# Residual adds and squares of two projections kept in SBUF instead of PSUM

### What is the reference?

```python
def rms_norm(x, g):
    xf = x.astype(jnp.float32)
    y = xf * lax.rsqrt(jnp.mean(xf * xf, axis=-1, keepdims=True) + RMS_EPS)
    return (y * g.astype(jnp.float32)).astype(x.dtype)
...
    mixed = jnp.concatenate([rms_norm(fox_o.reshape(B, T, FOX_WIDTH), g_fox_out),
                             rms_norm(mla_o.reshape(B, T, MLA_WIDTH), g_mla_out)], axis=-1)
    x = x + mixed @ w_o
    q = (rms_norm(x, g_mem) @ w_mq).reshape(B, T, MEM_HEADS, MEM_HEAD_DIM)
    s = jnp.einsum("bqhd,bmhd->bhqm", q, mem_k).astype(jnp.float32) * MEM_SCALE
    p = jax.nn.softmax(s, axis=-1).astype(mem_v.dtype)
    o = jnp.einsum("bhqm,bmhd->bqhd", p, mem_v).reshape(B, T, MEM_WIDTH)
    x = x + o @ w_mo
    hf = rms_norm(x, g_ffn)
    x = x + (jax.nn.silu(hf @ w_gate) * (hf @ w_up)) @ w_down
```

### What was edited?

In the w_o stage the product of bank pair and norm factor goes to `evt`, a tile in SBUF, and the residual add reads it there. In both stages the squares go to `tmp2`, a pair of tiles in SBUF, and the sum of squares reads them there. TensorE's waits for a bank pair then go by the multiplication (`s_wmt`) or, in the w_mo stage, by the residual add (`r_x`), and no longer by the sum of squares (`r_acc`).

```diff
-                    pe.wait_ge(r_acc, m - 3) if m > 3 else pe.wait_ge(r_sq, 1)
+                    pe.wait_ge(s_wmt, m - 2)
...
-            pe.wait_ge(r_acc, 6)
+            pe.wait_ge(s_wmt, 7)
             query(0, 0, 8, lambda k: pe.wait_ge(r_lo, k + 1))
...
-            pe.wait_ge(r_acc, 7)
+            pe.wait_ge(s_wmt, 8)
             query(1, 0, 8)
...
-                    pe.wait_ge(r_acc, 7 + m - 4) if m > 4 else pe.wait_ge(r_sq, 9)
+                    pe.wait_ge(r_x, 8 + m - 3)
...
-                pe.wait_ge(r_acc, 7 + (4, 5, 7, 6)[c])
+                pe.wait_ge(r_x, 8 + (5, 6, 8, 7)[c])
...
-                    activation(two(PAIR_WOM[m]), halves(xa[:, m, :]), ACT.Square).then_inc(r_sq, 1)
+                    activation(tmp2[:, m % 2, :], xa[:, m, :], ACT.Square).then_inc(r_sq, 1)
...
-                    activation(two(PAIR_MO[m]), halves(xb[:, m, :]), ACT.Square).then_inc(r_sq, 1)
+                    activation(tmp2[:, m % 2, :], xb[:, m, :], ACT.Square).then_inc(r_sq, 1)
...
-            def square_sum(m, at, count, pair):
+            def square_sum(m, at, count):
 
                 dve.wait_ge(r_sq, at + m + 1)
                 need(dve, r_acc, count + m - 1)
-                v.tensor_tensor(halves(sqacc[:, 0:T]), halves(sqacc[:, 0:T]), two(pair), ALU.add).then_inc(r_acc, 1)
+                v.tensor_tensor(sqacc[:, 0:T], sqacc[:, 0:T], tmp2[:, m % 2, :], ALU.add).then_inc(r_acc, 1)
...
-                v.tensor_tensor(two(PAIR_WOM[m]), two(PAIR_WOM[m]), halves(rstd[:, :]), ALU.mult).then_inc(s_wmt, 1)
+                v.tensor_tensor(halves(evt[:, :]), two(PAIR_WOM[m]), halves(rstd[:, :]), ALU.mult).then_inc(s_wmt, 1)
                 dve.wait_ge(s_wmt, m + 1)
-                v.tensor_tensor(halves(xa[:, m, :]), halves(xa[:, m, :]), two(PAIR_WOM[m]), ALU.add).then_inc(r_x, 1)
+                v.tensor_tensor(xa[:, m, :], xa[:, m, :], evt[:, :], ALU.add).then_inc(r_x, 1)
```

More of the change, by code:

```diff
@@ L1822, in _ @@
                 if m >= 2:
-                    square_sum(m - 1, 0, 0, PAIR_WOM[m - 1])
-            square_sum(7, 0, 0, PAIR_WOM[7])
+                    square_sum(m - 1, 0, 0)
+            square_sum(7, 0, 0)
             for m in range(4, 8):
@@ L1896, in _ @@
                 if m >= 2:
-                    square_sum(m - 1, 8, 7, PAIR_MO[m - 1])
+                    square_sum(m - 1, 8, 7)
             low3(7)
-            square_sum(7, 8, 7, PAIR_MO[7])
+            square_sum(7, 8, 7)
             def t_sum(n, a, b):
```

### What does the profiler show before the change?

One profiled execution on the slowest core, in us unless ns is written; L12 is line 12 of the kernel. 1 busy time (PEld: TensorE's weight loads), 2 busy tenths in 40 slices (PEclk: granted clock), 3 DMA queues, 4 the chain that ended last, 5 costly groups with the idle time before them and its releaser, 6 DMA issues.

```text
span 879.4 us, 16075 instructions
## 1 busy us (share of the span) xinstructions
PE 841.9 (96%) x5933; PEld 781.7 (89%) x5933; DVE 539.9 (61%) x887; ACT 401.7 (46%) x739; POOL 361.8 (41%) x212
## 2 busy tenths in 40 slices
PE   6999999999999899999899999999999999999995
PEld 6987987777777799998589999999999998999995
DVE  6256454665565764543547999999999989411214
ACT  6443454545556623444536555555555565222210
POOL 2643854445412553652129243333333334443320
PEclk9999999999999999999999999999999999999998
DMA  7332521100103423333003222222222233232203
GB/s 249 103 105 74 171 87 39 58 1 19 48 1 117 159 74 96 120 119 99 0 23 123 96 75 87 88 92 93 93 94 95 95 114 108 66 91 85 66 1 108
DMA packets 26391, 75.49 MB, mean 86 GB/s; under 512 B 3024, under 2 KB 7448, under 8 KB 26200
## 3 DMA queue, kind: packets, MB, share of 16 engines
q1 hardware_dynamic: 26336, 74.74, 26.7%
HBM read 68.20 MB, written 6.53 MB: 85 GB/s over the span
## 4 chain that ended last, share of the span: by engine, by line
PE 91%; DVE 3%; issue 3%; ACT 1%; POOL 0%; DMA 0%; DVEq 0%; SPq 0%; ACTq 0%
PE ps L457 27%; PE ps L459 26%; PE ps L458 26%; PE ps L624 4%; PE ps L608 2%; PE ps L860 1%; PE ps L475 1%; PE ps L587 1%; PE ps L483 1%; PE ps L588 1%; PE ps L630 1%; PE ps L593 1%; PE ps L694 0%; DVE xb L2080 0%; DMA xs<-x_t 0%
## 5 line engine op out<-in xcount | busy, mean ns | idle before, releaser
L457 PE MATMUL ps<-hhi,whi 128*128 128x288 f32 x896 | 269.7, 301 | 10.7 <-DVE hlo L1510 6.9
L458 PE MATMUL ps<-hhi,wlo 128*128 128x288 f32 x896 | 265.8, 297 | 0.0
L459 PE MATMUL ps<-hlo,whi 128*128 128x288 f32 x800 | 237.5, 297 | 0.0
L2105 POOL TENSOR_TENSOR wlo<-wraw,whi 128x1024 fp32r<-128x1024 f32 (+1 forms) x48 | 113.6, 2372 | 218.6 <-ACT whi L1026 218.4
L457 PEld LDWEIGHTS ps<-hhi,whi 128*128 128x128 f32 x896 | 169.9, 190 | 13.0 <-issue 9.6
L1026 ACT ACTIVATE whi<-wraw 128x1024 fp32r<-128x1024 f32 (+3 forms) x138 | 114.8, 839 | 133.3 <-PE ps L459 119.8
L458 PEld LDWEIGHTS ps<-hhi,wlo 128*128 128x128 f32 x896 | 169.6, 189 | 0.2
L459 PEld LDWEIGHTS ps<-hlo,whi 128*128 128x128 f32 x800 | 151.3, 189 | 0.0
L2247 POOL TENSOR_TENSOR wlo<-wraw,whi 128x512 fp32r<-128x512 f32 x60 | 79.0, 1332 | 150.8 <-ACT whi L1026 150.8
L459 PE MATMUL ps<-hidlo,whi 128*128 128x288 f32 x352 | 103.9, 295 | 0.0
L2261 POOL TENSOR_TENSOR wlo<-wraw,whi 128x1024 fp32r<-128x1024 f32 (+1 forms) x24 | 56.7, 2369 | 77.6 <-ACT whi L1026 77.6
(11 more groups left out here) (287 smaller groups left out, 1850.5 us busy)
## 6 DMA issues: line engine op xcount, KB each, us to landing
wraw<-w_ff SPq DMA_DIRECT2D x44, 512.0 KB, 4.1
wraw<-w_front SPq DMA_DIRECT2D x41, 512.0 KB, 3.6
wraw<-w_down SPq DMA_DIRECT2D x16, 512.0 KB, 3.6
wraw<-w_down SPq DMA_DIRECT2D x8, 384.0 KB, 3.2
wraw<-w_front SPq DMA_DIRECT2D x7, 384.0 KB, 3.4
xs<-x_t SPq DMA_DIRECT2D x8, 288.0 KB, 5.7
xa<-x_t SPq DMA_DIRECT2D x8, 288.0 KB, 4.8
out_y<-xb SPq DMA_DIRECT2D x16, 144.0 KB, 1.9
```

Source lines behind the costliest of these rows:

```text
L457: nc.tensor.matmul(out, lh, rh, start=start, stop=False)
L458: nc.tensor.matmul(out, ll, rh, start=False, stop=False)
L459: return nc.tensor.matmul(out, lh, rl, start=False, stop=stop)
L2105: g.tensor_tensor(wlo[:, b % 3, 0:n], wraw[:, b % 2, 0:n], f(whi[:, b % 3, 0:n]), ALU.subtract).then_inc(f_lo, 1)
```

### What were the times without the change?

| | |
|---|---|
| time, median of 3 runs | 880.92 us |
| profiled execution, its own time | 881.17 us |
| its span | 879.4 us |
| PE busy | 841.9 us (96%) |
| DVE busy | 539.9 us (61%) |
| ACT busy | 401.7 us (46%) |
| POOL busy | 361.8 us (41%) |
| chain that ended last | PE 91%, DVE 3%, issue 3%, ACT 1% |

### What was expected?

TensorE was taken to bound the kernel in both changed stages. Bank releases 0, w_o tail 3 and w_mo statistics 1 us sum to 4 us on 880.9, predicting 885.0 us, 8 times in 10 between 881.0 and 890.0.

### Did it help?

Run time went up by 1.1%.

The changed kernel takes 890.9 us (median of 6 runs, 886.65 to 893.54) against 881.04 us (879.79 to 882.86) before it beside it: ratio 1.0108, 95% interval 1.0089 to 1.0128. It is slower by 9.9 us, more than twice the 4 us that were forecast, and above the range. The profiled execution took 888.72 us, 7.55 us more than the one of before.

A forecast was written before the change was run, and what follows sets the result against it.

The forecast's parts named there:

- No gain from earlier bank releases: Both changed stages: TensorE is already fully busy, so earlier release of PSUM banks buys nothing; gain priced at 0 us.
- An operation with two SBUF operands waits for GpSimd's subtraction: Both stages: an SBUF-only VectorE operation waits for GpSimd's running one; an add hit at 364.65 would wait 1.9 us.
- The tail of the w_o stage some 4 us later, of which 1 to 3 us are slack: w_o stage: two or three waits in a row delay its tail 4 us; query projection's slack 1 to 3 us.
- I take 3 us lost there: Query projection behind the w_o stage: late low parts, read from about 382 us, cost 3 us, estimated from the waits.
- A last sum held by 2.4 us delays the statistics by some 1 us: w_mo stage: the add still reads PSUM; a last sum held 2.4 us (half of 4.77) delays statistics some 1 us.

### Why was the prediction too low?

The changed kernel took 890.9 us, not 885.0 (881 to 890 as the range). The kernel before took 881.04 us beside it. The main cause: GpSimd's subtractions (the low parts of the weights and of the memory's keys) now hold VectorE's residual adds of the w_o stage and the sums of squares of both stages, whose operands all lie in SBUF since the change. With only the w_o stage changed the kernel took 888.75 us against 881.79 before; with GpSimd's work in that stage left out as well it took 882.29 us, ratio 0.9999 (0.9984 to 1.0014). The new operands, waits and tiles stayed there, and leaving the same work out of the kernel before gained nothing (883.13 us).

What held, step by step:

- **No gain from earlier bank releases.** From 360 to 380 us, in the w_o stage, TensorE is busy 20.00 of 20.00 us before and after, and without GpSimd's work the changed stage takes the time of before.
- **An operation with two SBUF operands waits for GpSimd's subtraction.** After the change an add takes 2.68 us and a sum 2.95 us, 0.76 and 0.74 before. The sum ended 0.62 us after GpSimd's pair. The Trainium skill, page "SBUF — State Buffer", section "Who interferes with whom", says that VectorE's `tensor_tensor` with both inputs in SBUF contends with GpSimd's reads, that the port pair the two share is an exclusive lock, and that issue order decides who blocks. For GpSimd's two-input subtraction the trace agrees; for its multiplication by a gain it mostly does not (a sum that ran within one took its usual 0.74 us).
- **The tail of the w_o stage some 4 us later, of which 1 to 3 us are slack.** The last low parts begin 4.87 us later, 4.4 us of that from this stage. TensorE then waited 2.3 us for them, so some 2 us were slack.

What failed:

- **"I take 3 us lost there", the term of the w_o stage: what its late tail makes TensorE wait.** It is mis-sized. With that stage alone changed the kernel was slower by 0.72% (0.46 to 0.97%), about 6 us; in the profiled execution of the changed kernel the stage puts TensorE back 4.5 us. The term counted the wait (2.3 us) and not what it does to TensorE. Behind it the granted clock is 0.50, which is 1.2 GHz, for 15 matmuls from 385.06 to 388.61 us, and that costs 1.6 us more. A late tail of the same size made by extra VectorE multiplications, with GpSimd's work left out, gave the same wait of 2.3 us, the same fall and 0.50% (0.35 to 0.65%), and the 0.22% left between the two is within the intervals; with throwaway matmuls in the wait the clock stayed at 1.00 and the next step of TensorE came 1.5 us earlier in the trace, though the whole time was lower by only 0.55 us, which the noise does not tell from nothing. The Trainium skill, page "TensorE: Matmul & The Clock Gate", section "What's actually happening", says that the clock is set by how busy the engine has been recently. The traces of these two kernels agree: in one TensorE stood still before the fall, in the other it worked and the clock did not fall.
- **"A last sum held by 2.4 us delays the statistics by some 1 us", the term of the w_mo stage.** With that stage alone changed the kernel was slower by 0.32% (0.15 to 0.48%), some 2.8 us; in its trace 1.6 us come from the stage, and that this is near the forecast 1 us is luck, as the mechanism is another. TensorE's sum over the features was on time. The moved sums held GpSimd back, its last weight subtraction ended 2 us later, and with it VectorE's last weight sum, which that subtraction held (2.89 us, 0.68 before); the copy of the norm's factor stood in the queue behind that sum, and TensorE waited 1.2 us for the copy. This chain is read from the traces and was not tried by itself.

What stays open: the profiled execution of the changed kernel, 888.72 us, is under its median, and its trace explains 7.5 us. About 1.5 us of these are a stretch at half clock from 730 to 740 us, behind a wait of 2.1 us that both kernels have. The clock also fell there with the kernel before when GpSimd's work was left out, so that stretch is not put down to the change. Nor does each such wait cost clock: in the trace of the kernel before, the clock is 0.50 behind waits of 1.8 and 1.7 us (426 to 429 and 443 to 446 us) and 1.00 behind waits of 2.0 and 2.1 us (290 to 294 and 730 to 734 us). Behind the new wait of 2.3 us it fell in all three traces that have that wait. The changed kernel's executions spread over 886.65 to 893.54 us, and those above 892 us have the lowest mean clocks (0.983); in the batches that list the clock, the kernel before has 0.984 to 0.992. Why some executions lose more clock than others, none of the runs tells.

### What carries over to other kernels?

An operand in PSUM can be what keeps a VectorE operation out of GpSimd's way: before squares, products or partial sums are moved to SBUF, look up what GpSimd does in that stretch, and price each two-input operation at the rest of GpSimd's running instruction. Then follow the delay both ways, to the queue behind it on VectorE and to GpSimd's own next work. When a full TensorE gets a new wait of some microseconds, put the half-clock stretch that may follow it into the sum, here 1.6 us on 2.3.

### What was not expected of the hardware?

GpSimd's instructions differ in what they do to VectorE. Its subtraction of two SBUF tiles held VectorE's operations for up to 2.2 us beyond their own time, but its multiplication by a gain (one SBUF tile and a per-partition factor) let most of them through. The trace of the changed kernel in the w_mo stage, GpSimd and under it VectorE:

```profile
463.32 6.67 POOL L2228 TENSOR_SCALAR hf<-xb,gains 128x576 f32<-128x576 f32 x3
469.96 2.51 POOL L2223 TENSOR_TENSOR wlo<-wraw,whi 128x1024 fp32r<-128x1024 f32 x1
...
479.45 4.72 POOL L2228 TENSOR_SCALAR hf<-xb,gains 128x576 f32<-128x576 f32 x2
```

```profile
463.88 0.74 DVE L1806 TENSOR_TENSOR sqacc<-sqacc,tmp 128x576 f32<-128x576 f32 x1
...
465.22 0.80 DVE L1885 SCALAR_TENSOR_TENSOR hlo<-xb,gains,hhi 128x576 fp32r<-128x576 f32 x1
465.95 0.74 DVE L1806 TENSOR_TENSOR sqacc<-sqacc,tmp 128x576 f32<-128x576 f32 x1
...
470.11 2.97 DVE L1806 TENSOR_TENSOR sqacc<-sqacc,tmp 128x576 f32<-128x576 f32 x1
...
480.69 1.22 DVE L1885 SCALAR_TENSOR_TENSOR hlo<-xb,gains,hhi 128x576 fp32r<-128x576 f32 x1
```

The sum at 463.88 us and the low part and the sum at 465 us ran at their usual 0.74, 0.80 and 0.74 us amid three such multiplications; the sum at 470.11 us, begun during a subtraction, took 2.97 us. The multiplication is not free of it either: the low part at 480.69 us, begun amid two of them, took 1.22 us, 0.4 us more than usual. GpSimd pays too: those three took 6.67 us against 6.00 before, and the pair of weight subtractions at 374 us took 5.28 against 4.75 us for the same pair before.
